# The convolution's taps placed one plan step apart on VectorE, and SiLU behind them on ScalarE

### What does this kernel compute?

```python
def causal_short_conv(x, buf, w):
    t = x.shape[1]
    xc = jnp.concatenate([buf, x], axis=1)
    out = sum(xc[:, j:j + t] * w[j] for j in range(CONV_W))
    return jax.nn.silu(out), xc[:, t:]

qb, kb, vb = jnp.split(xb.astype(jnp.float32), [B_HEADS * B_KEY_DIM, 2 * B_HEADS * B_KEY_DIM], axis=-1)
qb = l2_normalize(qb.reshape(bsz, t, B_HEADS, B_KEY_DIM)) * (B_KEY_DIM ** -0.5)
kb = l2_normalize(kb.reshape(bsz, t, B_HEADS, B_KEY_DIM))
```

### What does the change do?

A second list, SPREAD, is derived from PLAN. A 'conv' at position n stays there, and three 'tap' entries are added behind positions n, n + 1 and n + 2. A 'silu' of q, k or v is put at its old position or 2.5 positions behind its last 'conv', whichever is later, but ahead of the next 'conv', 'pz' or 'l2', and becomes four entries, one per block, which stand together. VectorE and ScalarE walk SPREAD; TensorE, GpSimd and the DMA queue of SyncE still walk PLAN. The instructions themselves are the same.

```diff
-def act_silu(q, k, gi, kind):
+def act_silu(q, k, gi, kind, b):
...
-    for b in range(4):
-        src = k.acc[:, b, 0:T]
...
+    src = k.acc[:, b, 0:T]
...
+def spread_plan():
+
+    at = []
+    conv = {}
+    for n, p in enumerate(PLAN):
+        if p[0] == 'conv':
+            conv[p[1], p[2]] = n
+            at.append((n, 0, p))
+            at += [(n + j, 1, ('tap', p[1], p[2], j, p[3])) for j in range(3)]
+        elif p[0] == 'silu':
+            last = {'k': 7, 'q': 3, 'v': 11, 'z': None}[p[2]]
+            pos = n if last is None else max(n, conv[p[1], last] + 2.5)
+            pos = min([pos] + [m - 0.1 for m in range(n + 1, len(PLAN)) if PLAN[m][0] in ('conv', 'pz', 'l2')][:2])
+            at += [(pos, 2, ('silu', p[1], p[2], b)) for b in range(4)]
+        else:
+            at.append((n, 0, p))
+    return [p for _, _, p in sorted(at, key=lambda y: y[:2])]
+
+
+SPREAD = spread_plan()
...
 def dve_conv(q, k, p):
     e, S = q.e, k.sig
-    gi, ch, u = p[1], p[2], p[3]
+    gi, ch, j, u = p[1:]
...
-    for j in range(3):
-        if j > 0:
-            q.wait_ge(*S['conv_s'].at(gi, ch, j - 1))
...
+    if j > 0:
+        q.wait_ge(*S['conv_s'].at(gi, ch, j - 1))
...
-    for p in PLAN:
+    for p in SPREAD:
         if p[0] == 'mtr':
             dve_mixer_hb(q, k, 16)
...
-        elif p[0] == 'conv':
+        elif p[0] == 'tap':
             dve_conv(q, k, p)
```

More of the change, by code:

```diff
@@ L1072, in act_silu @@
     T = nt * 128
-    if gi >= 2 and kind == 'q':
+    if gi >= 2 and kind == 'q' and b == 0:
         q.wait_ge(*S['sqq'].at(last_of(gi - 2)))
-    if gi >= 2 and kind == 'z':
+    if gi >= 2 and kind == 'z' and b == 0:
         q.wait_ge(*S['oz'].at(last_of(gi - 2)))
-    for b in range(4):
-        src = k.acc[:, b, 0:T]
[L1079 to L1088, removed]
+    src = k.acc[:, b, 0:T]
+    if kind == 'z':
+        q.wait_ge(*S['pe_free'].at(UNIT[('pz', gi, b)]))
+        out = k.zsT[sl][:, b, 0:T]
+    else:
+        q.wait_ge(*S['conv'].at(gi, {'k': 4, 'q': 0, 'v': 8}[kind] + b))
+        out = src
+    if kind in ('q', 'v'):
+        src = src.rearrange("p (t n) -> p t n", n=128)
+        out = k.KQV[sl][:, 0:nt, b, 1 if kind == 'q' else 2, :]
+    e.activation(out=out, in_=src, func=AF.Silu).then_inc(*S['silu'].by(gi, kind, b))
 def act_soft(q, k, gi):
@@ L1224, in act_program @@
         elif p[0] == 'silu':
-            act_silu(q, k, p[1], p[2])
+            act_silu(q, k, p[1], p[2], p[3])
         elif p[0] == 'soft':
             act_soft(q, k, p[1])
-        else:
+        elif p[0] != 'tap':
             act_project(q, k, p)
@@ L1336, in dve_conv @@
     q.wait_ge(*S['hist_in'].at(gi, ch))
-    for j in range(3):
-        if j > 0:
-            q.wait_ge(*S['conv_s'].at(gi, ch, j - 1))
[L1340 to L1350, removed]
+    if j > 0:
+        q.wait_ge(*S['conv_s'].at(gi, ch, j - 1))
+    if gi == 0:
+        a = acc.rearrange("p (b t) -> p b t", t=8)
+        x = e.scalar_tensor_tensor(out=a, in0=k.ss[cc % 2][:, :, j:j + 8], scalar=k.convw[:, ch, j:j + 1], in1=a,
+                                   op0=ALU.mult, op1=ALU.add)
+    else:
+        x = e.scalar_tensor_tensor(out=acc, in0=k.st[cc % 2][:, j:j + T], scalar=k.convw[:, ch, j:j + 1], in1=acc,
+                                   op0=ALU.mult, op1=ALU.add)
+    if j < 2:
+        x.then_inc(*S['conv_s'].by(gi, ch, j))
+    else:
+        x.then_inc(*S['conv'].by(gi, ch))
 def dve_soft(q, k, gi):
```

### What did one profiled run look like?

One profiled execution on the slowest core, in us unless ns is written; L12 is line 12 of the kernel. 1 busy time (PEld: TensorE's weight loads), 2 busy tenths in 40 slices (PEclk: granted clock), 3 DMA queues, 4 the chain that ended last, 5 costly groups with the idle time before them and its releaser, 6 DMA issues.

```text
span 2394.6 us, 37507 instructions; the slowest of 8 cores (2378.3 to 2394.6 us)
## 1 busy us (share of the span) xinstructions
PE 1900.1 (79%) x13786; PEld 1025.8 (43%) x13915; DVE 794.5 (33%) x1408; ACT 761.3 (32%) x1558; POOL 419.8 (18%) x478
## 2 busy tenths in 40 slices
PE   0999979999464477787777877399992999979998
PEld 0444454444332244445444555254441444454443
DVE  1132232422334335435544544223232232231311
ACT  1132232322332154444544533234441121231211
POOL 1010100101233222222113132123341010100101
PEclk9999989999676688888898888799996999989999
DMA  9951130261411300000000026332369310120201
GB/s 187 178 117 47 39 110 16 71 132 53 55 31 55 84 28 6 8 25 6 6 23 10 6 54 110 70 119 88 107 168 192 96 71 27 48 94 1 88 1 53
DMA packets 66009, 160.50 MB, mean 67 GB/s; under 512 B 15395, under 2 KB 33315, under 8 KB 60806
## 3 DMA queue, kind: packets, MB, share of 16 engines
q1 hardware_dynamic: 48886, 107.12, 13.7%
q0 software_dynamic: 16944, 50.97, 13.3%
HBM read 168.37 MB, written 42.65 MB: 88 GB/s over the span
## 4 chain that ended last, share of the span: by engine, by line
PE 65%; DMA 9%; DVE 9%; issue 6%; ACT 6%; POOL 3%; DVEq 0%; SPq 0%; ACTq 0%; POOLq 0%
PE ps L482 14%; PE ps L485 14%; PE ps L502 12%; PE ps L561 4%; PE ps L907 4%; PE ps L914 2%; DMA Xn<-x_p 2%; DVE acc L1345 2%; PE ps L938 2%; ACT P L1158 2%; DMA x_d<-Xr 2%; DVE nmax L1474 1%; DMA hB<-h_d 1%; PE ps L718 1%; DMA Sst<-st_delta 1%
## 5 line engine op out<-in xcount | busy, mean ns | idle before, releaser
L482 PE MATMUL ps<-hT,wup 128*128 128x512 bf16 (+1 forms) x1727 | 369.3, 355 | 65.5 <-DVE hT L1252 59.0
L485 PE MATMUL ps<-hT,wup 128*128 128x512 bf16 (+1 forms) x1731 | 363.1, 351 | 1.7 <-issue 0.2
L502 PE MATMUL ps<-wdn,actT 128*128 128x512 bf16 x1466 | 323.9, 379 | 12.1 <-DVE actT L1302 10.6
L1607 POOL TENSOR_TENSOR Xr<-Xr,tmp 128x1024 f32<-128x1024 f32 x51 | 119.7, 2348 | 1127.3 <-DVE tmp L1289 1077.7
L1302 DVE TENSOR_TENSOR actT<-ps,sg 128x512 bf16<-128x512 f32 (+1 forms) x220 | 134.4, 611 | 534.8 <-PE ps L485 517.0
L1005 ACT ACTIVATE sg<-ps 128x512 bf16<-128x512 f32 (+1 forms) x220 | 117.1, 533 | 491.8 <-PE ps L482 468.1
L482 PEld LDWEIGHTS ps<-hT,wup 128*128 128x128 bf16 x1760 | 161.7, 100 | 235.1 <-issue 76.7
L485 PEld LDWEIGHTS ps<-hT,wup 128*128 128x128 bf16 x1760 | 161.8, 99 | 172.8 <-issue 11.9
L561 PE MATMUL ps<-hB,wfm 128*128 128x512 bf16 (+1 forms) x840 | 203.1, 400 | 34.6 <-DMA hB<-h_d 22.3
L502 PEld LDWEIGHTS ps<-wdn,actT 128*128 128x128 bf16 x1496 | 144.8, 98 | 184.0 <-issue 14.0
L907 PE MATMUL ps<-hC,wgate 128*128 128x512 bf16 (+1 forms) x640 | 132.3, 351 | 30.1 <-DMA hC<-h_d 30.1
(11 more groups left out here) (254 smaller groups left out, 2382.9 us busy)
## 6 DMA issues: line engine op xcount, KB each, us to landing
wup<-w_up POOLq DMA_DIRECT2D x22, 1024.0 KB, 21.5
x_d<-Xr SPq DMA_DIRECT2D x34, 512.0 KB, 4.4
Xr<-x_d SPq DMA_DIRECT2D x34, 512.0 KB, 4.0
Xn<-x_d SPq DMA_DIRECT2D x17, 512.0 KB, 5.5
Xn<-x_p SPq DMA_DIRECT2D x16, 512.0 KB, 5.9
Xr<-x_p SPq DMA_DIRECT2D x16, 512.0 KB, 4.2
y_p<-Xr SPq DMA_DIRECT2D x16, 512.0 KB, 2.7
wdn<-w_down POOLq DMA_DIRECT2D x4, 1536.0 KB, 74.1
```

What stands on the lines that cost most here:

```text
L482: x = e.matmul(bank(k, b, T), lhsT=k.wup[:, j, 0, c, :], rhs=k.hT[:, c, 0:T], start=(c == 0), stop=(c == 7))
L485: x = e.matmul(bank(k, b + 1, T), lhsT=k.wup[:, j, 1, c, :], rhs=k.hT[:, c, 0:T], start=(c == 0), stop=(c == 7))
L502: x = e.matmul(bank(k, b + hh), lhsT=k.actT[:, j, i * 128:(i + 1) * 128], rhs=k.wdn[:, j, hh * 512:(hh + 1) * 512], start=(j == 0), stop=( ...
L1607: e.tensor_tensor(out=k.Xr[:, s, :], in0=k.Xr[:, s, :], in1=k.tmp[:, :], op=ALU.add).then_inc(*S['x_add'].by(ph, n))
```

### What were the times without the change?

| what | value |
|---|---|
| time, median of 3 runs | 2402.13 us (2398.04 to 2468.73) |
| profiled execution: its time / its span | 2396.26 us / 2394.6 us |
| spans of the eight cores | 2378.3 to 2394.6 us |
| PE busy | 1900.1 us (79%) |
| DVE busy | 794.5 us (33%) |
| ACT busy | 761.3 us (32%) |
| POOL busy | 419.8 us (18%) |
| line 1345, the taps | 144 of 840 ns mean, 120.5 us busy, 97.9 us idle before them |

### What was expected?

It took the order of short steps in several chains as the bound, not VectorE's or ScalarE's throughput. 36 convolutions times 0.55 us of idle TensorE, about 20 us, halved to 10 us, gave 2391 us, range 2368 to 2410 us.

### What happened to the run time?

The edit saved 1.4% of the run time.

The kernel became faster by 1.4%: the ratio to the kernel before is 0.9863, 95% interval 0.9835 to 0.9892, so about 2367 us against 2400 us. (The plain median of its four runs is 2407.43 us, because in two of them the cores of one die ran at a lower granted clock; ratios here compare undisturbed runs.) The profiled execution took 2366.83 us, its slowest core 2365.2 us.

A forecast was written before the change was run, and what follows sets the result against it.

The forecast's parts named there:

- the step behind the first tap: VectorE's order: it may start up to 1.7 us earlier, by two taps and their gaps; all 144 taps stay.
- the wait that the forecast named for it: VectorE, before the attention's maximum: 93.5 us of waiting, an example of time the two later taps move into.
- the moved SiLUs: ScalarE, groups 2 to 4: nearly all SiLUs stay where they are; it waited only 10.8 us for taps at k SiLUs.
- the idle time that TensorE gets back: TensorE behind 36 convolutions: 0.55 us each, about 20 us if all were alike; half taken, 10 us.
- its figure for the whole span: Taps on the chain that ended last, over the whole span: 2%, about 48 us.
- the 3.2% that the forecast read from 1000 to 1100 us: The taps' share of the chain in the stretch from 1000 to 1100 us.
- the splitting: Convolution taps set apart: the step after the first tap starts earlier, the two others move into VectorE's waiting time.
- The way to slower: Later taps stuck behind a step waiting for TensorE, up to 15.6 us, or crowded in groups 0 and 1; over 2% slower: 0.06.
- the 24 us feared for groups 0 and 1 together: Later taps behind the next convolution's first tap, ScalarE holding PSUM: about 1 us on each of 24 convolutions, 2424 us.

### Why was the prediction right about the sign and short in size?

The main cause of the outcome, 1.4% faster (ratio 0.9863): in 11 of the 36 convolutions of groups 2 to 4 the block of three taps stood right ahead of a VectorE step that TensorE takes next, the DeltaNet's scaled product Nn or a level Pw of its inverse. The change lets that step go ahead of two of the three taps. All 36 lie in one stretch of the mixer stage, which took 512.5 us before and 475.6 us after (means of eight cores); the mixer stretch below is that one. With the taps apart in these 11 alone TensorE's idle time in it fell by 16.1 of the 22.9 us that the whole change saves there; with the taps apart in the other 25 alone it fell by 2.6 us.

The forecast was 2391 us, a gain of some 10 us, in a range of 2368 to 2410 us. The gain was 33 us, to about 2367 us: the direction and the mechanism held, the size was a third of what came, and the range was met only at its edge.

- **Held: no work goes, a wait does.** The forecast said that the step behind the first tap starts up to 1.7 us earlier. Where a Pw stood right behind a block, TensorE's wait fell by 1.71 us (3.43 to 1.72). At the four Nn it fell by 2.7 us each (18.2 to 7.3 us in all), more than the forecast's most, since the block took 3.74 to 4.33 us there and not 2.46. Not shown is where the two taps went: the wait that the forecast named for it, 93.5 us before the attention's maximum, is 92.0 us afterwards.
- **Held: the moved SiLUs do not matter.** With every SiLU back at its old place and the taps apart in the late groups only, the mixer stretch was 474.4 us, against 475.6 us with the whole change and 512.5 us before.
- **Mis-sized: the idle time that TensorE gets back.** The forecast took 0.55 us, one wait for kdec behind one block, times 36 convolutions, and halved it: 10 us. It came to 22.9 us. The sample was a place that the change does not touch: the two steps behind that convolution have no VectorE part, so its taps stayed together and the wait was 0.54 us afterwards. The mean that it stood for was not a mean of like places either: 1.5 us in each of 11, 0.1 us in each of 25. The waits by name, TensorE for Nn 18.2 us in 4 and for Pw 20.4 us in 11, gave a better bound beforehand, 38.6 us; the change took them to 7.3 and 11.8 us. So did the chain of waits: the forecast quotes its figure for the whole span, 2% or about 48 us of taps, and then does not use it. Over the mixer stretch on one core the taps hold 8.1% of 513 us, 42 us, and after the change 4.0% of 473 us, 19 us; the 3.2% that the forecast read from 1000 to 1100 us came from a part with four convolutions, one of them of the 11.
- **Left out: TensorE's clock.** For the same matmuls its busy time in that stretch fell from 393.0 to 379.0 us, 14 us of the gain, while the mean granted clock rose from 0.863 to 0.897. At one Pw, after the wait of 3.43 us, the next matmuls ran at 1.2 GHz (granted clock 0.50); after the one of 1.72 us that the change made of it they ran at 2.4 GHz (1.00). In the seven kernels measured the clock is lowest (0.863) where idle time is largest (119.6 us), and 0.897 to 0.907 in the four with 88.8 to 97.2 us of it, though the one with the least idle time has 0.900, not the highest. No run changed the clock by itself, so that the shorter waits raised it is what the rows suggest, not isolated. The Trainium skill ("TensorE: Matmul & The Clock Gate", section "What's actually happening") says that the array's clock is gated by how busy it has lately been, with 1.2 and 2.4 GHz as its two levels; the trace agrees on the two levels, with a projection of eight matmuls at 3.52 us and at 1.90 us.
- **Not needed: the splitting.** The forecast took the gain from setting the taps apart, so that a step follows the first of them. Keeping the three taps together and putting the whole block one plan step later gave the same idle time (96.6 us against 96.7) and a stretch of 470.3 us. One urgent step ahead of the block is all that is needed here. The next step is then behind the whole block, and TensorE pays 15.2 us of waits for kdec (the DeltaNet's decayed keys) and Obf (the attention's output). But it waits for Nn no more at all, since Nn is no longer behind the first tap's own wait for ScalarE either (2.90 us ahead of the tap at one such place).
- **The way to slower did not open.** The forecast's way to a slower kernel was later taps stuck behind a step that waits, or crowded in groups 0 and 1. Later taps did hold others up (ScalarE waited 18.1 us for them at SiLU and 15.9 us at its copies to st, against 6.1 and 2.7 us at those places before), but the part from tile 0 to tile 1, where convolutions stand close, took 188.6 us against 187.3, far from the 24 us feared for groups 0 and 1 together.
- **What is still on the table:** with two of the three taps left out in these groups the mixer stretch is 463.5 us, so the two later taps, 54 us of VectorE's work, cost 49 us before the change and 12 us after it.

### What carries over to other kernels?

In a kernel whose engines share one plan, look for long filler work that stands directly ahead of a step the bottleneck engine takes next, and move the whole filler one step back; splitting it was not needed here. Size such a change from the bottleneck's waits by the name of what it waited for, over the whole stretch, and check in the plan that the change alters the place you sample. Where TensorE is paced by short waits, count its busy time too: here it fell by 14 us, at a higher granted clock, on top of 23 us of idle time.

### What was not expected of the hardware?

A block of three taps took 2.46 us alone, 2.84 to 3.05 us in at least seven places of groups 2 to 4 where GpSimd made one product of SBUF tiles at the same time, and 3.74 to 4.33 us in the four places where it made two or three; these are the four ahead of kkt, the step that makes Nn. One of them, VectorE and TensorE and then GpSimd of the kernel before, core 0:

```profile
981.35 4.33 DVE L1345 SCALAR_TENSOR_TENSOR acc<-st,convw,acc 128x512 f32<-128x512 f32 x3 [2.90 <-ACT acc L1052]
...
986.53 1.12 PE L699 MATMUL ps<-cf,Nn 64*64 64x64 f32 x16 [5.67 <-DVE Nn L1418]
```

```profile
980.95 1.16 POOL L1724 TENSOR_TENSOR qd<-KQV,EG 128x512 bf16<-128x512 bf16 x1
982.07 1.61 POOL L1725 TENSOR_TENSOR kde<-KQV,EG 128x512 bf16<-128x512 bf16 x1
983.64 1.48 POOL L1730 TENSOR_TENSOR sqq<-KQV 128x512 bf16<-128x512 bf16 x1
```

The block ahead of Nn was the costliest: TensorE waited 5.67 us there, 2.65 us after the change. This slowing is not what the change removed, since the whole block one step later still took 4.33 us and gained as much. The Trainium skill ("SBUF — State Buffer", section "Who interferes with whom") says that a VectorE instruction with two SBUF inputs contends with a GpSimd instruction that reads SBUF; a tap reads st and acc, and the trace agrees, with both sides slowed (kde took 1.61 us here and 1.16 us in another place of the same core's trace).
